# Latent chunks first, context last, within each head of a grouped attention

### What is the reference?

```python
def gqa_mixer(h_ctx, h_lat, ...):
    ...
    k_all = jnp.concatenate([k_c, k_l], axis=1)
    v_all = jnp.concatenate([v_c, v_l], axis=1)
    y_l = blocked_attend(q_l, k_all, v_all, GQA_SCALE)... @ wo   # latents read context + latents
    y_c = attend(q_c, k_c, v_c, GQA_SCALE)... @ wo               # context reads context alone
...
x = x + g1 * y_lat
x = x + g2 * swiglu(modulate(x, norm2_g[i], sh2, sc2), ffn_w1[i], ffn_w3[i], ffn_w2[i])
# and the same for ctx, with its own modulation
```

### What does the change do?

`attn` of layer 1 is given the chunks in the order 1, 2, 3, 4, 0 in place of 0, 1, 2, 3, 4, and the FFN of layer 1 takes the context last among the chunks whose norm is late. Layer 2 has no context chunk among its queries, and is as before.

```diff
     def ffn(self, l, chunks, then):
 
         early, late = self.split(l, 1, chunks)
+
+        late.sort(key=lambda n: (l, n) == (1, 0))
         if l + 1 < DEPTH:
             self.spawn("mod", self.gen_mod(l + 1))
...
                 self.pump(1, ("next", "out", "alt", "val"))
-        self.attn(l, chunks, heads, 1.0)
+        self.attn(l, [1, 2, 3, 4, 0], heads, 1.0)
```

### Where does the old version spend its time?

One profiled execution on the slowest core, in us unless ns is written; L12 is line 12 of the kernel. 1 busy time (PEld: TensorE's weight loads), 2 busy tenths in 40 slices (PEclk: granted clock), 3 DMA queues, 4 the chain that ended last, 5 costly groups with the idle time before them and its releaser, 6 DMA issues.

```text
span 3957.6 us, 62557 instructions; the slowest of 8 cores (3950.4 to 3957.6 us)
## 1 busy us (share of the span) xinstructions
PE 3730.5 (94%) x23315; PEld 1911.9 (48%) x23315; DVE 1576.4 (40%) x2556; ACT 1570.7 (40%) x2252; POOL 506.2 (13%) x650
## 2 busy tenths in 40 slices
PE   5999999998989878999998999998999999999999
PEld 4454455554555554555543544543444444444446
DVE  3555232326455543323244334335233265523223
ACT  3326101028877773010275655666200152430113
POOL 1112011121000000112110000000122111201111
PEclk9999999999999989999999999999999999999999
DMA  8458265673000202656642011020467644723435
GB/s 166 43 65 85 30 65 64 73 84 34 10 12 9 23 1 30 68 61 72 78 43 20 9 14 13 9 25 1 53 76 81 66 48 46 70 22 39 40 37 118
DMA packets 469684, 188.20 MB, mean 48 GB/s; under 512 B 433168, under 2 KB 435856, under 8 KB 468880
## 3 DMA queue, kind: packets, MB, share of 16 engines
q0 software_dynamic: 460896, 161.78, 39.5%
q1 hardware_dynamic: 8496, 22.42, 1.7%
HBM read 337.51 MB, written 8.39 MB: 87 GB/s over the span
## 4 chain that ended last, share of the span: by engine, by line
PE 86%; ACT 5%; issue 3%; DVE 3%; DMA 1%; SPq 0%; DVEq 0%; ACTq 0%
PE PSA L997 32%; PE PSA L1007 16%; PE PSA L1129 7%; PE PSA L1103 6%; PE PSA L1039 6%; PE PSA L1018 5%; PE PSA L1027 3%; PE PSA L1110 2%; ACT PL L1233 2%; PE PSA L1049 2%; DMA PP<-x 1%; PE PSA L1150 1%; PE PSA L1172 1%; PE PSA L1182 1%; PE PSA L961 1%
## 5 line engine op out<-in xcount | busy, mean ns | idle before, releaser
L997 PE MATMUL PSA<-PL,WR 128*128 128x512 bf16 (+1 forms) x5760 | 1191.3, 368 | 3.8 <-ACT TF L1256 3.8
L997 PEld LDWEIGHTS PSA<-PL,WR 128*128 128x128 bf16 x5760 | 561.4, 98 | 607.7 <-issue 9.0
L1256 ACT ACTIVATE TF<-PSA 128x512 f32<-128x512 f32 (+1 forms) x396 | 226.3, 573 | 1458.6 <-PE PSA L997 1400.3
L1432 DVE TENSOR_TENSOR PL<-TF,PSA 128x512 bf16<-128x512 f32 (+1 forms) x396 | 260.4, 658 | 1034.7 <-PE PSA L997 987.7
L1007 PE MATMUL PSA<-PL,WR 128*128 128x512 bf16 (+1 forms) x3168 | 657.6, 367 | 0.0
L1306 ACT ACTIVATE PP<-PSA 128x1024 bf16<-128x1024 f32 (+1 forms) x584 | 581.6, 1017 | 187.0 <-PE PSA L1110 133.9
L1007 PEld LDWEIGHTS PSA<-PL,WR 128*128 128x128 bf16 x3168 | 306.0, 98 | 322.4
L1441 DVE SCALAR_TENSOR_TENSOR XT<-PSA,MOD,XT 128x512 f32<-128x512 f32 (+1 forms) x432 | 311.3, 721 | 331.9 <-PE PSA L1007 330.8
L914 POOL DMA_DIRECT2D WR<-ffn_w x288 | 263.7, 920 | 1029.9 <-PE PSA L997 506.0
L1129 PE MATMUL PSA<-VX,PP 128*128 128x129 bf16 x4640 | 368.4, 221 | 15.9 <-DVE OB L1541 15.0
L1103 PE MATMUL PSA<-PL 128*128 128x512 bf16 (+1 forms) x1168 | 348.0, 380 | 20.7 <-ACT PP L1306 19.2
(11 more groups left out here) (116 smaller groups left out, 2639.4 us busy)
## 6 DMA issues: line engine op xcount, KB each, us to landing
WR<-ffn_w POOLq DMA_DIRECT2D x192, 256.0 KB, 7.0
FP<-ada_w POOLq DMA_DIRECT2D x176, 256.0 KB, 5.5
WR<-ffn_w POOLq DMA_DIRECT2D x96, 224.0 KB, 4.6
WR<-conv_w_in POOLq DMA_DIRECT2D x48, 256.0 KB, 7.2
WR<-conv_w_out POOLq DMA_DIRECT2D x32, 256.0 KB, 6.6
out<-FP SPq DMA_DIRECT2D x32, 256.0 KB, 2.4
PL<-ada_w POOLq DMA_DIRECT2D x16, 256.0 KB, 27.3
VX<-x SPq DMA_DIRECT2D x8, 512.0 KB, 11.1
```

Source lines behind the costliest of these rows:

```text
L997: m = e.matmul(self.PS[b][:, 0:sz], wt[:, q, :], self.pl(h_base(l, 1) + q, n), start=q == 0, stop=q == 7)
L1432: e.tensor_tensor(self.pl(8 - h_base(l, 1) + it["fi"], n), self.TF[it["s1"][0]][:, 0:sz], self.PS[it["p3"][0]][:, 0:sz], ALU.mult).then_in ...
```

### What were the times without the change?

| what | value |
|---|---|
| median of 3 runs | 3959.89 us (3957.70 to 3959.92) |
| the profiled execution's own time | 3959.18 us |
| its span on the slowest core (core 4) | 3957.6 us |
| spans of the 8 cores | 3950.4 to 3957.6 us |
| mean granted TensorE clock, dies 0 and 1 | 0.985, 0.987 |
| TensorE busy | 3730.5 us, 94% |
| VectorE / ScalarE busy | 1576.4 us / 1570.7 us, 40% each |
| the chain that ended last | TensorE 86%, ScalarE 5%, issue 3%, VectorE 3% |

### What did the forecast say?

TensorE was taken to bound the kernel (94% busy, 86% of the chain of waits). Terms of -6 + 10 - 5.5, about -1.5 us, with perhaps 2 back on ScalarE, gave 3960 us, range 3950 to 3971.

### Faster or slower?

The edit hardly moved the run time (-0.42%).

The change makes the kernel faster: the time after over the time before is 0.9958 (95% interval 0.9949 to 0.9968), about 17 us less. The profiled execution took 3938.46 us, against 3959.18 before. The forecast was no change to speak of, 3950 to 3971 us. In some executions of every kernel here, cores went through long stretches at a lower granted clock, so kernels are also compared by the lengths of stages, and by the median span of the cores whose mean granted clock was 0.981 or more: in the runs of the experiments 3953.5 and 3954.0 us for the kernel before, in its own runs 3935.6 for the changed one.

The account below looks back on a forecast made before the run.

Parts of the forecast that it names:

- The attention's middle cannot gain much: Attention between head boundaries: the chunks' ring order keeps context between chunk 4 and chunk 1, so little gain; no size given.
- the ring: Attention's chunk order across heads: chunks follow cyclically, so context still stands between chunk 4 and chunk 1 at every head boundary.
- The end of the last head: Last head into FFN: what moves is where finished chunks are projected, normalised and handed over; terms -6 + 10 - 5.5 us.
- behind chunk 3's norm: FFN's start: TensorE's 7.98 us wait for the next chunk's copy falls on the same place in the order and stays.
- the new one behind chunk 4's norm: FFN's start: context's copy now follows chunk 4's norm, a new wait of about 7 us and 3 of clock.
- the one behind chunk 2's norm: FFN's start before: 8.34 us idle; filled after the change, saving an estimated 4 us idle and 2 of lost clock.
- The sum: Last head and FFN's start: -6 + 10 - 5.5, about -1.5 us, with perhaps 2 given back by extra ScalarE work.
- a mean clock of 0.55: Granted clock after a stall, in a 10 us stretch of the kernel before: 4.5 us read as lost.

### Why was the prediction wrong?

The main cause of the gain: in the attention's heads, the context's output was finished just when the next head's queries were generated, and its projections shared two PSUM banks with them; with the context last they come after the query generation. Heads 1 to 6, from the context's scores of one head to those of another, fell from 354.3 to 340.7 us, 13.6 of the 16.2 us that the attention and the FFN's start gained. With the old order of scores kept and only the context's projections queued behind chunk 4's, the six heads took 341.7 us, and the median span of the cores whose mean granted clock was 0.981 or more fell from 3954.0 to 3942.6, so the place of the projections is the cause, and not the order of the scores. That the two banks are the reason is read from the waits and the plan; no run gave the two kinds of work banks of their own.

- **"The attention's middle cannot gain much": this step failed.** The prediction argued that the chunks follow each other in a ring, so that the order at a head's boundary is the same. That holds for scores, exponentials and drains. It does not hold for the side work, because a head's query generation is tied to the head's first chunk and not to the ring. Turning the ring by one place moves every output against the queries: the first output of a head is ready after nine pairs in place of one, and projections among the queries fall from 18 to 11 in two heads. A row of the waits before named it, the projection waiting for ScalarE's logarithm of a query norm that it has no use for, 3.2 us in six waits in each pair of heads (0.5 after). The prediction gave the middle one sentence and no row.
- **What the traces show of the cost.** Two heads fell from 118.1 to 113.5 us, by 4.6. On two cores with as many matmul records (949 and 948) TensorE's busy time fell by 0.9 of that, from 106.8 to 105.9 us, and the rest was idle time. A projection on 256 columns, two matmuls that take TensorE 0.22 us, waited up to 1.40 us for the logarithm, and the scores that follow it in the plan came after it. The Trainium skill, "PSUM — Partial Sum Buffer", section "Engine vs sequencer instructions", says that matmuls start in program order; the trace agrees: the scores at 1180.21 us begin right after the projection that had waited until 1179.99. The list of waits puts 2.7 us down to this one wait, but it is not the price by itself: with the context's whole output started later in the old order it fell to 0.5 us too, and two heads still took 117.96 us, while more projections met the next head's queries in even heads and waits of other pieces grew. All waits of side work until one of the two banks had been read out came to 7.2 us before, 4.7 in the changed kernel, 4.6 with the context's projections behind chunk 4's, and 6.0 with the context's output later; the runs do not split the gain further. The Trainium skill, "Perfetto Trace Analysis", section "Optimization Strategy", says that a gap which repeats on the engine that should be saturated can mean too little PSUM for the next tile; the trace agrees, with the wait for the logarithm six times in each pair of heads.
- **The end of the last head: about right.** The prediction counted from the queue which chunks are normalised within attention (1 and 2) and which in the FFN (3, 4 and context), and this held. TensorE's wait for the copy of the next chunk's transposed output stayed at 7.98 us behind chunk 3's norm; the new one behind chunk 4's norm, put at about 7 us, was 7.83; the one behind chunk 2's norm, 8.34 us, went, and that norm held up the exponentials for 3.98. The sum, put at about 0, was 2.2 us less from the first scores to the end of the FFN's start and 4.2 in a core's span, with that part of the change made alone. Its single terms were not taken apart. One of its readings was too high: for a stretch of 10 us at a mean clock of 0.55 it put 4.5 us down as lost, but TensorE was busy for 6.69 us of it, and work at half the full clock loses half its time, so by these numbers at most 3.3 us were lost (an estimate).
- **The sort was not priced.** The changed order without the sort of the FFN's late chunks took 8.7 us more from the first scores to the end of the FFN's start, with two waits of 8.39 and 5.81 us for context, which without the sort the FFN takes ahead of chunks 3 and 4. The prediction's count happened to be of the sorted order, so no error came of it.
- **The range** of 3950 to 3971 us was set by the clock and the waits at the FFN's start alone, and so left out the main term.

What stays open: 2 to 3 us of the gain fall behind this stretch (from the FFN's first product with its third weight to the end, 2337.0 us before and 2334.2 after on core 4). The run with only the last head changed has them too (2334.4), but the changed kernel with the queries generated later, whose last head is the same, does not (2337.8); no run took them apart.

### What carries over to other kernels?

When loops are turned or reordered, look at what stays tied to the loop's beginning, here the generation of the next head's queries, and list which pieces of side work meet in time before and after; two kinds of side work that take turns on a small set of PSUM banks can stall TensorE for longer than the work lasts (here up to 1.40 us for a projection of 0.22). A wait whose releaser has nothing to do with the waiting line's data was here the sign of such a shared buffer, and it is worth a row in a prediction even where each wait is under 1.5 us, if it recurs in every head. The size of one such wait is not the gain, though: when it goes, others can take its place, so the length of the whole stretch is what to compare. Holding one item back in a first-in-first-out queue is no way to test it: it holds back all that follows, and the cost turns up in the next head.

### What did the runs show of the hardware?

Where the order of the work is the same, a stall repeats to a few hundredths of a microsecond: TensorE's wait for the copy of a transposed output behind chunk 3's norm measured 7.98 to 8.01 us in all seven kernels, on all eight cores of each. Head lengths repeat as closely: the six heads of the changed kernel took 340.6 to 340.7 us on all eight cores.

The granted clock is less regular. In the kernel before, the even heads took 58.7 to 58.8 us on core 4, at a granted clock of 1.00. On core 7 each took 60.2 to 60.4, at 0.97 (head 2 in the row below), and on five other cores the last of them, head 6, took 60.2 to 60.4. On cores 4 and 7 alike TensorE waits 1.17 us near the end of such a head; behind it the granted clock was 0.75 over 5 us on core 7 and 1.00 on core 4. None of heads 1 to 6 of the changed kernel shows this.

```profile
1092.69:1153.06 60.37, 54.55 (x469) 33.55 (x467) 29.65 (x54) 45.62 (x58) 2.33 (x3) 0.97 0.12 14
```
